# Router logits taken from the unnormed rows, and the first pair's gate weights loaded into two other slots

**Profile.** One profiled execution on the slowest core, in us unless ns is written; L12 is line 12 of the kernel. 1 busy time (PEld: TensorE's weight loads), 2 busy tenths in 40 slices (PEclk: granted clock), 3 DMA queues, 4 the chain that ended last, 5 costly groups with the idle time before them and its releaser, 6 DMA issues.

```text
span 862.6 us, 9566 instructions
## 1 busy us (share of the span) xinstructions
PE 771.5 (89%) x3919; PEld 402.9 (47%) x3919; DVE 335.1 (39%) x623; ACT 198.6 (23%) x368; POOL 71.9 (8%) x101
## 2 busy tenths in 40 slices
PE   1599999999998899899999879886899999999983
PEld 0276676657555676424335334334543434334331
DVE  2352436658603655603133123214632314223313
ACT  3123224323203553302111012002411102111101
POOL 3100000000072540100000000002100000000000
PEclk9999999999998999999999999999999999999997
DMA  9967757707668947999999999999949999999991
GB/s 353 411 243 294 285 234 292 283 10 293 252 96 273 69 143 266 420 422 421 421 421 421 421 423 421 421 413 414 421 169 423 422 419 422 420 422 420 423 409 52
DMA packets 50047, 285.92 MB, mean 331 GB/s; under 512 B 5136, under 2 KB 6216, under 8 KB 19280
## 3 DMA queue, kind: packets, MB, share of 16 engines
q1 hardware_dynamic: 46720, 277.89, 79.2%
q0 software_dynamic: 3056, 6.81, 5.2%
q10 hardware_dynamic: 224, 0.57, 0.2%
HBM read 284.16 MB, written 1.07 MB: 331 GB/s over the span
## 4 chain that ended last, share of the span: by engine, by line
PE 62%; SPq 13%; DMA 10%; DVE 10%; ACT 3%; issue 2%; ACTq 0%; POOLq 0%; POOL 0%; DVEq 0%
PE bank L904 16%; SPq L517 12%; PE bank L932 9%; DMA sb_ring<-in_w_up 7%; PE bank L576 4%; PE bank L662 3%; PE bank L659 3%; PE bank L634 3%; PE bank L635 3%; PE bank L636 3%; DMA sb_ring<-in_w_mod 3%; PE bank L748 2%; PE bank L885 1%; PE bank L947 1%; PE bank L886 1%
## 5 line engine op out<-in xcount | busy, mean ns | idle before, releaser
L904 PE MATMUL bank<-sb_ring_b,sb_gathered 128*64 128x512 f32 x512 | 142.4, 595 | 9.1 <-DMA sb_ring_b<-in_w_up 4.1
L904 PE MATMUL bank<-sb_ring,sb_gathered 128*64 128x512 f32 x512 | 142.6, 595 | 8.7 <-DMA sb_ring<-in_w_up 6.2
L904 PEld LDWEIGHTS bank<-sb_ring,sb_gathered 128*64 128x64 f32 x512 | 43.9, 137 | 80.3 <-issue 69.0
L904 PEld LDWEIGHTS bank<-sb_ring_b,sb_gathered 128*64 128x64 f32 x512 | 43.9, 137 | 79.2 <-issue 72.4
L932 PE MATMUL bank<-sb_ring,sb_moe_arena 128*64 128x512 f32 x256 | 72.5, 610 | 4.1 <-ACT sb_moe_arena L1271 4.1
L932 PE MATMUL bank<-sb_ring_b,sb_moe_arena 128*64 128x512 f32 x256 | 70.8, 595 | 2.7 <-ACT sb_moe_arena L1271 2.7
L1750 DVE TENSOR_TENSOR sb_moe_arena<-sb_moe_arena,bank 128x512 f32<-128x512 f32 x16 | 17.3, 1079 | 130.1 <-PE bank L904 130.1
L1764 DVE SCALAR_TENSOR_TENSOR sb_moe_arena<-bank,sb_moe_arena 128x512 f32<-128x512 f32 x32 | 22.6, 747 | 109.3 <-PE bank L932 109.3
L576 PE MATMUL bank<-sb_ring,sb_small 128*32 128x512 f32 x384 | 49.0, 636 | 14.5 <-DMA sb_ring<-in_w_mod 14.5
L662 PE MATMUL bank<-sb_mixer_arena,sb_ring 128*128 128x256 f32 (+1 forms) x192 | 57.1, 451 | 0.0
L1267 ACT ACTIVATE sb_moe_split<-sb_moe_arena 128x512 fp32r<-128x512 f32 x32 | 20.2, 631 | 128.3 <-DVE sb_moe_arena L1764 127.9
(11 more groups left out here) (242 smaller groups left out, 1083.2 us busy)
## 6 DMA issues: line engine op xcount, KB each, us to landing
sb_ring<-in_w_mod SPq DMA_DIRECT2D x24, 2048.0 KB, 12.5
sb_ring_b<-in_w_gate SPq DMA_DIRECT2D x32, 1024.0 KB, 20.8
sb_ring_b<-in_w_up SPq DMA_DIRECT2D x32, 1024.0 KB, 21.5
sb_ring<-in_w_down SPq DMA_DIRECT2D x32, 1024.0 KB, 26.6
sb_ring<-in_w_gate SPq DMA_DIRECT2D x32, 1024.0 KB, 26.0
sb_ring_b<-in_w_down SPq DMA_DIRECT2D x32, 1024.0 KB, 26.2
sb_ring<-in_w_up SPq DMA_DIRECT2D x32, 1024.0 KB, 26.1
sb_ring<-in_w_in SPq DMA_DIRECT2D x8, 2048.0 KB, 17.5
```

What stands on the lines that cost most here:

```text
L904: last = mm(bank[64 * e:64 * e + 64, :], xT[:, k, at:at + 64], w[e][:, k * F:(k + 1) * F], start=k == 0, stop=k == KC - 1, tile_position=( ...
```

**Old kernel.**

- median of three runs: 864.32 us (863.68 to 864.68)
- the profiled execution's own time: 864.44 us
- its span: 862.6 us
- TensorE busy: 771.5 us, 89%
- VectorE busy: 335.1 us, 39%
- ScalarE busy: 198.6 us, 23%
- GpSimd busy: 71.9 us, 8%
- bytes moved: 285.92 MB, 331 GB/s over the span
- mean granted TensorE clock: 0.986 of full speed

**Task.**

```python
def rms_norm(x, g):
    xf = x.astype(jnp.float32)
    y = xf * lax.rsqrt(jnp.mean(xf * xf, axis=-1, keepdims=True) + EPS)
    return (y * g.astype(jnp.float32)).astype(x.dtype)

def modulate(u, shift, scale):
    return u * (1 + scale) + shift

def grouped_moe(u, w_router, b_router, w_gate, w_up, w_down):
    s = jax.nn.sigmoid(jnp.einsum('bld,de->ble', u, w_router).astype(jnp.float32))
    sb = s + b_router.astype(jnp.float32)
...
    for e in range(N_EXPERTS):
        h = jax.nn.silu(u @ w_gate[e]) * (u @ w_up[e])
        y = y + gates[..., e:e + 1] * (h @ w_down[e])
    return y
...
        h_l = h_l + g1 * y_l
        h_l = h_l + g2 * grouped_moe(modulate(rms_norm(h_l, norm2_g[layer]), sh2, sc2),
                                     w_router, b_router, w_gate[layer], w_up[layer], w_down[layer])
```

**Change tried.** The router's weights are multiplied by the modulation's scale ahead of time (`router_weights`), and the shift's share of each logit is summed once and spread by a matmul of ones. TensorE transposes the rows of `h` themselves, the transposed chunks are copied without modulation, and VectorE applies the row's `rstd` and adds the shift's share to the logits. `norm_only` goes; ScalarE writes the high half of the normed rows from `h`, and VectorE the low half in one fused operation each. The columns of scale and shift are loaded a second time in natural order by eight small GpSimd DMAs for each of the four. Five of the matmuls that keep TensorE busy ahead of the second routing go.

One of the buffers of the output projection's split weights moves from the top of the arena to a low part (`out_low_split`), and the experts' slots are renumbered so that the first pair's two gate matrices go to `ring_b` slots 2 and 3. Their loads now wait for the attention's last values (`pv_done`) and are issued ahead of the last load of the mixer's ring.

```diff
+        with nc.sbuf_tensor("sb_out_low_split", [P, 8 * KB], F32R) as out_low_split:
+            pass
...
-        w_hi = [area(kb - 60.25, [PW], split) for kb in (60.25, 68.25, 108.25, 76.25)]
-        w_lo = [area(kb - 60.25, [PW], split) for kb in (64.25, 72.25, 112.25, 80.25)]
+        w_hi = [area(0, [PW], split), area(8, [PW], split), area(0, [PW], out_low_split), area(16, [PW], split)]
+        w_lo = [area(4, [PW], split), area(12, [PW], split), area(4, [PW], out_low_split), area(20, [PW], split)]
...
         def m_slot(m):
             s = m % MRING
-            return ring_b[:, s, :] if s < MRING - RING else ring[:, (N_MOE0 + s) % RING, :]
+            return ring_b[:, (s + 2) % RING, :] if s < MRING - RING else ring[:, (N_MOE0 + s) % RING, :]
...
             def load_moe(m, part):
 
-                if m < MRING - RING:
+                if m < 2:
+                    sp.wait_ge(pv_done, BH * NT // 2)
+                elif m < MRING - RING:
                     sp.wait_ge(y_done, 2 * NT)
...
+            for n, item in enumerate(RING_A):
+                if n == N_MOE0 - 1:
+                    for part in range(2):
+                        load_moe(0, part)
+                if n >= RING:
+                    sp.wait_ge(*used_a(n - RING))
...
-            for m in range(0, M_LAYER, 2):
+            for m in range(2, M_LAYER, 2):
...
                 for tt in range(NT):
-                    pe.wait_ge(s["u2"], NT * l + tt + 1)
+                    pe.wait_ge(*((h1_ready, 4) if l == 0 else (pool_h, 2 * tt + 2)))
+                    if tt == 0:
+                        pe.wait_ge(s["router"], 2 * l + 1)
+                        mm(psum[5][:, 32:48], cst[:, C_ONES:C_ONES + P], wr_sum, start=True,
+                           stop=True).then_inc(s["router"], 1)
                     for k in range(KC):
                         last = tr(psum[k // 2][:, (k % 2) * T + tt * P:(k % 2) * T + (tt + 1) * P],
-                                  u2[:, tt, k * P:(k + 1) * P], ident)
+                                  h[:, tt, k * P:(k + 1) * P], ident)
...
-            keep_clock(0, 5)
             moe(1)
...
-                act.wait_ge(s["u2"], NT * l + 1)
-                A(u2_hi[0], u2[:, 0], ACT.Copy).then_inc(s["u2T_act"], 1)
+                act.wait_ge(s["router"], 2 * l + 2)
+                A(shift_row, psum[5][:, 32:48], ACT.Copy)
                 for b in (0, 2):
                     act.wait_ge(s["u2T_ps"], 4 * l + b + 1)
                     for k in (2 * b, 2 * b + 1):
-                        last = modulated(u2T[:, k, :], psum[b][:, (k % 2) * T:(k % 2 + 1) * T], l, k)
+                        last = A(u2T[:, k, :], psum[b][:, (k % 2) * T:(k % 2 + 1) * T], ACT.Copy)
                     last.then_inc(s["u2T_act"], 1)
-                A(u2_hi[1], u2[:, 1], ACT.Copy).then_inc(s["u2T_act"], 1)
+                for tt in range(NT):
+                    act.wait_ge(n_rstd, NT * NORM_MOE[l] + tt + 1)
+                    A(u2_hi[tt].rearrange("p (k m) -> p k m", k=KC), h[:, tt].rearrange("p (m k) -> p k m", k=KC),
+                      ACT.Copy, scale=rstd[:, tt:tt + 1]).then_inc(s["u2T_act"], 1)
                 act.wait_ge(s["logits_ps"], l + 1)
                 A(logT, psum[4][:, 0:T], ACT.Copy).then_inc(s["logits_T"], 1)
-                act.wait_ge(s["logits"], l + 1)
-                A(rs[:, 16:48], psum[5][:, 0:32], ACT.Sigmoid).then_inc(s["scores"], 1)
+                act.wait_ge(s["scores"], 2 * l + 1)
+                A(rs[:, 16:48], rs[:, 242:274], ACT.Sigmoid).then_inc(s["scores"], 1)
...
+            def router_weights(l):
+
+                scale, shift = mod2N[:, l, 0, :], mod2N[:, l, 1, :]
+                dve.wait_ge(s_rt, 48)
+                V.tensor_tensor(wr_scaled, wr, scale.unsqueeze(2).to_broadcast([P, KC, 32]), ALU.mult)
+                link(V.tensor_tensor(wr_shift, wr[:, :, 0:16], shift.unsqueeze(2).to_broadcast([P, KC, 16]), ALU.mult))
+                V.tensor_reduce(wr_sum, wr_shift.rearrange("p k e -> p e k"), axis=AX.X,
+                                op=ALU.add).then_inc(L["router"], 1)
...
+            dve.wait_ge(s_col, 480)
+            router_weights(0)
             for n in range(NT, 2 * NT):
                 residual(n)
...
                 for b in (1, 3):
                     dve.wait_ge(s["u2T_ps"], 4 * l + b + 1)
-                    for k in (2 * b, 2 * b + 1):
-                        last = modulated(u2T[:, k, :], psum[b][:, (k % 2) * T:(k % 2 + 1) * T], l, k)
+                    last = V.tensor_copy(u2T[:, 2 * b:2 * b + 2, :], psum[b][:].rearrange("p (k t) -> p k t", k=2))
                     last.then_inc(s["u2T_dve"], 1)
+
+                def low(tt):
+                    dve.wait_ge(s["u2T_act"], 4 * l + 3 + tt)
+                    V.scalar_tensor_tensor(u2_lo[:, tt].rearrange("p (k m) -> p k m", k=KC),
+                                           h[:, tt].rearrange("p (m k) -> p k m", k=KC), rstd[:, tt:tt + 1],
+                                           u2_hi[tt].bitcast(F32).rearrange("p (k m) -> p k m", k=KC),
+                                           ALU.mult, ALU.subtract)
+
+                low(0)
+                dve.wait_ge(n_rstd, NT * NORM_MOE[l] + NT)
+                dve.wait_ge(s["logits"], l + 1)
                 for tt in range(NT):
-                    dve.wait_ge(s["u2T_act"], 4 * l + 3 * tt + 1)
-                    V.tensor_tensor(u2_lo[:, tt], u2[:, tt], u2_hi[tt].bitcast(F32), ALU.subtract)
-                dve.wait_ge(s["scores"], l + 1)
+                    last = V.scalar_tensor_tensor(t32[:, 16 * tt:16 * tt + 16], psum[5][:, 16 * tt:16 * tt + 16],
+                                                  rstd[:, tt:tt + 1], shift_row, ALU.mult, ALU.add)
+                last.then_inc(s["scores"], 1)
+                low(1)
+                dve.wait_ge(s["scores"], 2 * l + 2)
...
-            norm_only(NORM_MOE[0], L["u2"], 0)
             for b in ends(len(PLAN) - 1):
                 mod_rows_out(b)
             dve.wait_ge(s_rt, 48)
             moe(0)
+            dve.wait_ge(s_col, 640)
+            router_weights(1)
...
+            def load_natural_columns(n):
+
+                p, to = COLUMNS[n]
+                for k in range(KC):
+                    j = 2 * (p % 2) + k // 4
+                    pool.dma_start(mod2N[:, p // 6, to, k:k + 1],
+                                   modrow[32 * j:32 * j + 1, bank_of(p), k % 4 * P:(k % 4 + 1) * P]).then_inc(s_col, 16)
...
             for n in range(EARLY_ROWS):
                 load_row(n)
+            for n in range(3):
+                load_natural_columns(n)
```

More of the change, by code:

```diff
@@ L305, in build @@
         brt = area(37, [16], M)
+        wr_scaled = area(26, [KC, 32], M)
+        wr_shift = area(27, [KC, 16], M)
+        wr_sum = area(27.5, [16], M)
+        shift_row = area(27.75, [16], M)
         logT = area(33, [T], M)
@@ L330, in build @@
         lbw = small[:, 352:400]
+        mod2N = small[:, 352:384].rearrange("p (l a k) -> p l a k", l=2, a=2)
         ident = cst[:, C_ID:C_ID + P]
@@ L361, in build @@
         L = dict((n, sem(f"moe_{n}")) for n in (
-            "u2", "u2T_ps", "u2T_act", "u2T_dve", "logits_ps", "logits_T", "logits", "scores", "picked", "ranks", "routed", "h_ready"))
+            "router", "u2T_ps", "u2T_act", "u2T_dve", "logits_ps", "logits_T", "logits", "scores", "picked", "ranks", "routed", "h_ready"))
         pool_u, pool_ps, pool_T, pool_Ta, pool_y, pool_h = (
@@ L518, in load_moe @@
                         m_loaded[(m + part) % MRING], 16)
+            sp.dma_start(h[:], x[0].rearrange("(t p) d -> p t d", p=P)).then_inc(s_x, 16)
+            sp.dma_start(cx, ctx[0].rearrange("(t p) d -> p t d", p=P)).then_inc(s_x, 16)
+            sp.wait_ge(s_cst, 16)
+            sp.wait_ge(s_par, 64)
+            for n, item in enumerate(RING_A):
[4 more added lines that the diff above has]
+                    sp.wait_ge(*used_a(n - RING))
+                if item[0] == "mod":
+                    _, b, s = item
+                    src = w_mod[b // 3, 256 * s:256 * s + 256, 2048 * (b % 3):2048 * (b % 3) + 2048]
+                elif item[0] == "in":
+                    src = w_in[0][:, item[1] * F:(item[1] + 1) * F]
+                else:
+                    src = w_out[0][:, item[1] * F:(item[1] + 1) * F]
+                src = src.rearrange("(k p) n -> p k n", p=P)
+                sp.dma_start(slot_as(n, src.shape[1]), src).then_inc(loaded[n % RING], 16)
             def overflow_moe(l):
@@ L833, in route @@
                 for tt in range(NT):
-                    pe.wait_ge(s["u2"], NT * l + tt + 1)
+                    pe.wait_ge(*((h1_ready, 4) if l == 0 else (pool_h, 2 * tt + 2)))
[3 more added lines that the diff above has]
+                           stop=True).then_inc(s["router"], 1)
                     for k in range(KC):
                         last = tr(psum[k // 2][:, (k % 2) * T + tt * P:(k % 2) * T + (tt + 1) * P],
```

(21 more changed lines are left out.)

**Forecast.** Weight loads were taken to bound the kernel from 337.54 us to the first expert stage's end. That stage ending 6.5 us earlier, and nothing gained or 0.4 us lost in the second routing, gave 857.5 us, range 853.5 to 861.5.

**Effect.** Run time stayed within half a per cent, up by 0.39%.

The changed kernel takes 867.12 us (median of 8 runs, 865.1 to 870.28), against 864.18 us (8 runs, 863.68 to 865.6) for the kernel before. The ratio is 1.0039 with a 95% interval of 1.0023 to 1.0055: slower by 0.4%, where 857.5 us was forecast. The profiled execution took 866.94 us, with a span of 865.1 us (862.6 before) and a mean granted TensorE clock of 0.967 (0.986 before).

A forecast was written before the change was run, and what follows sets the result against it.

The forecast's parts named there:

- the early loads fill the room in the stream: Weight stream from 321 us: 7.1 us of room, 1.5 us more after 337.5 us, about 1 us off for the start.
- the first stage ends 6.5 us earlier: First expert stage: earlier dense weight stream, less about 1 us lost to the later first routing, ends it 6.5 us earlier.
- the first routing gets about 2 us longer: First routing: high halves and VectorE's work on the path delay the first gate matmul about 2 us; stream loses about 1.
- the ring held: First expert stage: ring fills at about 370 us, fifth load can be issued at 367.55 us, so it barely holds.
- the pair of high and low halves: First routing: both high halves stand before the logits' copy, 1.06 us more; VectorE also writes a low half there.
- the second routing gains nothing: Second routing: norm leaves (about 3 us), but table load, copies and high halves replace it; no gain, perhaps 0.4 us lost.
- The strongest way to the other side: 24 column loads crowd bulk loads, delay VectorE's residual adds; clock falls after second routing: about 867 us; slower overall, chance 0.08.

**Why the prediction was wrong.**

The forecast was 857.5 us: 6.5 us gained in the first expert stage by an earlier stream of weights, and nothing gained or 0.4 us lost in the second routing. Taken off 864.3 us these terms give 857.8 to 858.2 us. The kernel became 2.9 us slower. The early loads brought their gain, and three costs took it back. The largest is one of which the forecast knew nothing: at the end of the first stage GpSimd multiplied the pooling weights just when VectorE had an operation of the critical path to do, and VectorE stood still until GpSimd was done (called the collision below). The medians, each set against the kernel before beside it, add up:

- Early loads and moved buffers with the old routing (the loads' half), GpSimd's multiplication held back by one wait: -6.1 us (857.27 for 863.38 us).
- The new routing and its column loads on top, with the high and low halves reading the columns in the order in which they lie: +2.3 us (860.42 for 864.22 us, 3.8 us below).
- The permuted reads of the high and low halves on top: +3.1 us (863.56 for 864.22 us).
- GpSimd no longer held back: +3.6 us (867.12 for 864.18 us).

The first two come from different sets of runs, in which the kernel before differed by 0.8 us, so the line between them is uncertain by as much.

**That the early loads fill the room in the stream, for 7.6 us: right, a little too large.** The forecast read 180 GB/s of room in 16.5 us as 7.1 us, added 1.5 us after 337.5 us and took off 1 us for the start. With the loads alone the stretch from 321 to 337.5 us carried 424 GB/s in place of 240 GB/s, and the last down matmuls of the first stage started at 570.12 us and not at 578.50 us. Of these 8.4 us 1.8 us are not the loads': executions of one kernel reach this stage at times that differ by up to 3.4 us, and this one had begun the mixer's last modulation matmuls at 335.67 us for 337.44 us. Counted from these, the last down matmuls come after 241.1 us in two executions of the kernel before, and after 234.5 and 234.1 us in the two with the early loads and the old routing. So the loads gain 6.6 to 7.0 us.

**That the first stage ends 6.5 us earlier: wrong at its last step.** In the changed kernel the last down matmuls start 4.4 us earlier (574.11 us), and the residual rows are complete at 591.24 us, as before (591.21 us). In between, the last of VectorE's low halves took about 5.0 us instead of 0.7 us, while GpSimd multiplied the pooling weights for 4.5 us beside it. Both read two operands in SBUF. With one wait that keeps GpSimd back until VectorE has done it, the low halves took 1.35 us again, and the changed kernel took 863.56 us in place of 867.12 us. With the loads' half alone the same wait brought 860.92 us (beside 864.22 us) down to 857.27 us (beside 863.38 us), and on the kernel before it brought nothing (ratio 1.0015, 1.0001 to 1.0029). So the collision costs the changed kernel about 3.6 us, and it turns the loads' gain of 0.7% into 0.5%. The Trainium skill, on the page "SBUF — State Buffer" in the section "SBUF: two separate sides", calls the port pair that VectorE and GpSimd share an exclusive lock, which a VectorE operation with two SBUF inputs needs against a GpSimd operation that reads SBUF: whichever starts first has it for the whole instruction. This case's traces agree: VectorE's low halves ended at 588.38 us (582.69 + 5.69), 0.5 us after GpSimd's multiplication at 587.84 us (583.32 + 4.52), so that nearly the whole of the second one's 0.7 us of work came after it; and VectorE's adds, which read PSUM and one operand in SBUF, took 2.48 us for four with GpSimd beside them and without.

The kernel before was spared this by a margin of tenths of a microsecond: its GpSimd operation started at 588.25 us, after VectorE's second low half had begun at 587.74 us. Its start hangs on a load and VectorE's on the chain of matmuls, so everything that shifts the one against the other decides it anew. The routing's half alone, with the loads of the kernel before, was hit too in its profiled execution. Its median was 870.49 us.

**That the first routing gets about 2 us longer, of which the stream loses about 1 us: mis-sized.** The first gate matmuls started 7.0 us later (370.88 us for 363.85 us), and the fifth load went out at 374.57 us for 367.55 us. Counted from the modulation matmuls, the last down matmuls come after 236.8 us: of the 6.6 us that the loads alone gain 2.3 us were lost, and 3.9 us in the execution with GpSimd held back (238.4 us). The DMA rates of the changed kernel against those of the loads' half alone show where the stream lost, with 420 GB/s as the full rate:

- 321 to 337.5 us: 380 for 424 GB/s, 0.73 MB, 1.7 us of stream. This is the stretch in which most of the 24 small column loads move, issued from 315.8 to 328.4 us. All three executions with them and the early loads show 380 to 388 GB/s, both with the early loads alone 423 to 424 GB/s. That the column loads are the cause is read from this comparison; no run took them away alone.
- 346 to 364 us: 405 for 417 GB/s, 0.22 MB, 0.5 us.
- 364 to 380 us: 377 for 422 GB/s, 0.72 MB, 1.7 us. Here the full ring waits for the first gate matmuls.

With the loads alone the ring held, as forecast. The three stretches come to 3.9 us of stream, more than the 2.3 us that the stage lost in the same execution. TensorE's side shows that a late start is in part made good: from the first gate matmul to the last down matmuls it needed 214.7 us in the kernel before, of which 13.1 us were waits for expert weights, 207.1 us with the loads' half alone (6.4 us of waits) and 203.2 us in the changed kernel (3.3 us).

The term that was mis-sized most is the pair of high and low halves. The forecast took 1.06 us for each high half from the old copy, which read rows that VectorE had already permuted. The new one reads every eighth element of the residual row itself and takes 2.16 us, and the low half, 1.22 us in the kernel before, takes 2.06 us. With the permutation left out they took 1.17 and 1.28 us. From the start of the transposes to the first operation that picks the experts the kernel before needs 5.8 us, the changed kernel 10.0 us, and without the permutation 7.1 us: 2.9 of the 4.3 us are the permuted reads. The Trainium skill, on the page "SBUF — State Buffer" in the section "Door 1: The DMA port swizzle", says that each access which crosses to a new 16-byte line of SBUF pays a penalty, and puts the free stride at four float32 values. The trace agrees for ScalarE and for VectorE's operation with two inputs. It doesn't agree for VectorE's operation with one input: in the kernel before `norm_only` made the same permutation in 1.14 to 1.19 us, less than the 1.22 us of the low half, which reads as many elements in order.

A second term was missing. The last modulation weights were issued at 330.91 us behind the 4.2 MB of the early loads and took 14.16 us to land. TensorE waited 2.4 us for them. With the loads' half alone they took 12.5 us and TensorE waited 0.76 us, and with the column loads but no early loads they took 7.5 us, as in the kernel before (7.4 us). So the early loads make the larger part of the delay, and the column loads add to it beside them.

**That the second routing gains nothing and loses perhaps 0.4 us: right in its mechanism, too small.** The transposes do start earlier by the norm (612.33 us for 616.46 us), and ScalarE's table load, copies and both high halves do fill the time. But with halves of 2.16 us the first gate matmul comes 2.8 us later. With the permutation left out the routing took 23.3 us, as before, and the kernel 860.42 us, 3.1 us less than the same kernel with it. The second stage passes such a delay on almost in full: the spans differ by 2.5 us.

**The strongest way to the other side, crowding column loads and a lower clock for about 867 us: about the right time, for the most part for a wrong reason.** The early loads and the column loads did crowd each other, and VectorE was held up. It waited for the columns until 336.70 us, where with the column loads but no early loads they were there by 330.94 us:

```profile
336.70 0.43 DVE L1601 TENSOR_TENSOR sb_moe_arena<-sb_moe_arena,sb_small 128x256 f32<-128x256 f32 x1 [5.82 <-DMA sb_small<-sb_modrow]
```

That delayed a residual add by only 0.8 us (337.65 us for 336.87 us), and TensorE's wait for the last modulation weights hid it. The granted clock was lower after the first stage (0.54 from 586 to 594 us, 0.50, which is its level of 1.2 GHz, from 618 to 626 us). In the second routing that lengthened the fold of the logits (four matmuls) on the chain from 0.62 to 1.03 us. In the execution with GpSimd held back the clock was 0.66 between 594 and 602 us, and the pooling matmuls on the chain took 2.8 us longer; in the changed kernel itself the matmuls of the pooling stage took 5.54 and 7.17 us, as before.

The sum closes in the traces: -6.6 us by the loads, +2.3 us by the first routing and the column loads, -0.1 us because the changed kernel's execution began the stretch that much earlier, +4.4 us by the collision, +2.8 us by the second routing, in all +2.8 us, where the spans differ by +2.5 us.

What stays open is how often the collision occurs in executions without a profile. All three profiled kernels without the wait that had any part of the change showed it, the kernel before did not. The medians of the kernel before differed between two sets of runs by about 0.8 us and its runs spread from 861.26 to 866.58 us, which one profiled execution of it can't explain. Open too is what of the 2.3 us of the new routing without its permutation is order, what column loads and what clock.

**What to carry to other kernels.**

A load that lands earlier also starts whoever waited for it earlier. Before counting a gain, look at what the other engines do in the new position: a GpSimd operation with SBUF operands that is off the critical path can stop a VectorE operation on it for its whole length, and one wait that puts it beside VectorE work on PSUM is enough to avoid this. Take the time of an operation that changes its access pattern from a row with that pattern and on that engine; here ScalarE needed twice as long for every eighth element, while VectorE's operation with one input did not. Before comparing the time of an event in two traces, count it from an event that lies ahead of the change: two executions of the kernel before differed by 3.4 us at the same instruction and agreed in the distance from it. When a slow stage is hidden behind a stream of weights, a second copy of the same stage may not be: the same routing cost 2.8 us in full where the ring was already filled.

**What the runs showed of the hardware.**

- Small DMAs seem to cost far more of the stream than their bytes. With 24 column loads of 0.5 KB each, issued from 315.8 to 328.4 us, the DMA share between 321 and 337.5 us was 1.02 at 380 to 388 GB/s in three executions; without them it was 1.01 at 423 and 424 GB/s in two. Between 346 and 364 us, where the last eight of them move, the four executions with them show 405 to 407 GB/s and the four without them 417 to 420 GB/s.
- A load of 2 MB behind 4.2 MB on the same queue took 13.7 to 14.2 us from issue to landing with the column loads beside it, and 12.1 to 12.5 us without them. Without the 4.2 MB ahead of it it took 7.4 us, and 7.5 us with the column loads.
- A VectorE operation with two SBUF inputs next to a GpSimd operation with two SBUF inputs was stopped, not slowed. The pair of low halves took 5.69, 5.62 and 5.62 us in the three kernels in which they met, and 1.35 us in the others. VectorE's adds from PSUM were untouched by the same GpSimd operation.
